# Two hybrid layers on one core: float32 products of constants on TensorE's queue at the seams between stages

## The chip, the cores and the metric

The kernel runs on one core of a Trainium2 chip. The metric is the device time of one execution in microseconds. Each execution is a single launch; the time of a kernel is the median of its runs. PE is TensorE, PEld its weight loads, ACT is ScalarE, DVE is VectorE, POOL is GpSimd, SP issues most of the DMAs.

## What is computed

512 tokens of width 1024 go through two layers and a final norm, all in float32. Cut to its outline, the reference is

```
for l in range(2):
    h = rms_norm(x, norm_mix_g[l])
    proj = h @ w_in[l]                       # 1024 -> 3244, split into four mixers' inputs
    y_a = moba_attention(...)                # 4 heads of 64, causal, blocks of 256
    y_b = mamba2_ssd(...)                    # 4 heads of 64, state 128, chunks of 128
    y_c = mlstm_mixer(...)                   # 4 heads of 64, chunks of 128
    y_d = mla_attention(...)                 # 4 heads, 64 + 32 query dims, 64 value dims
    x = x + concat([y_a, y_b, y_c, y_d]) @ w_out[l]
    h2 = rms_norm(x, norm_ffn_g[l])
    x = x + hier_moe(h2, ...)                # best of 4 groups, best 2 of its 4 experts, width 256
return rms_norm(x, final_norm_g)
```

hier_moe has 16 experts; each token goes to two of them, weighted by the softmax of its group and of the two experts.

## The kernel before

The program is a row of blocks, one after the other: `setup`, then per layer `mixers`, `moe` (which holds `route_and_experts` and `combine`), and at the end `final_norm`. A block has one instruction list per engine. Engines run their lists in order and wait for each other on semaphores; each block ends with a barrier of all engines and a clearing of its semaphores (`clear`, line 204), so no engine begins the next block before the slowest has ended this one. Tokens lie in four tiles of 128.

`setup` loads the inputs and a tile `const` of ten 128x128 constants (identity, two masks, three averaging matrices and others). VectorE computes angles and then normalises the four token tiles (steps h0 to h3, lines 227 and 230); ScalarE makes two sine tables, and VectorE ends with one multiplication of them (line 288). TensorE does nothing here.

`mixers` is an order written out by hand (`schedule`), which all engines follow. TensorE first turns the normalised tokens (32 transposes, line 442) while ScalarE and VectorE split each turned tile into a high and a low part, ScalarE splits the first weights as they arrive by DMA (line 684) and GpSimd makes their low part (line 1108). Then come the projections (each of 24 products, line 431, in three passes high x high, high x low, low x high), the scans and the attention heads. A head has the parts `att_a` (scores), `att_e` (exponentials), `att_b` (the weights are turned on TensorE, line 583, and copied out by ScalarE and VectorE, lines 1054 and 1055) and `att_c` (weights times values). The last head is ("mla", 3); between its `att_b` and its `att_c` VectorE has also to finish and split half of the mixed outputs (`fin_c`, `out_split`, lines 1066 to 1077). Last comes `out`: the output projection of the four token tiles on TensorE, and per tile on VectorE the residual sum (line 1086, step x0 to x3) and the normalisation (lines 227 and 232). TensorE's part ends some microseconds before VectorE's last tile.

`route_and_experts` begins on TensorE with 32 transposes of the normalised tokens (line 1284), the router's product (line 1280, eight float32 products of 512 columns with 20 weights' columns), and four small transposes of the logits (line 1294). VectorE then chooses group and experts in a long serial chain that ends in `either` (line 1477, step "chosen"). TensorE counts places from it (14 products of 16 columns), `find` looks up each expert's token rows with products of two columns, and GpSimd gathers the rows by indirect DMA (line 1271). `turn` transposes the gathered rows of an expert (line 1320), ScalarE and VectorE split them into high and low parts (lines 1388 and 1516), `gate_up` does 24 products, `down` four float32 products of 128x128 by 128x512, which the profile records as eight. The loop on TensorE goes `gate_up(e)`, `turn(e + 1)`, `down(e - 1)`, `find(e + 3)`, `turn_hidden(e)` over the 16 experts. SP loads the weights of the first two experts at the block's start and those of the next only once the first gather has landed.

`combine` gathers each token's two expert rows, adds them on VectorE (lines 1705 and 1708, steps x0 to x3) and normalises (lines 227 and 230) for the next layer. TensorE does nothing there.

The eight PSUM banks are shared by hand: in `mixers`, `claim(b, engine, reader)` makes TensorE wait until the last reader of a bank is done and notes the next one.

Of the kernel before, what the change touches and what calls it, by code (L numbers as in the profile page):

```python
# [30 lines left out]
H = 4  # L31
# [125 lines left out]
def build(nc, A, known):  # L157

    seen = {}
    top = ExitStack()  # L160
    with top:
        def sb(ctx, name, shape, dt=F32):
            return ctx.enter_context(nc.sbuf_tensor(named(name), shape, dt))

        bank = [top.enter_context(nc.psum_tensor(f"bank{i}", [P, 512], F32)) for i in range(8)]
        const = sb(top, "const", [P, len(CONSTS), P])
        C = {n: const[:, i, :] for i, n in enumerate(CONSTS)}
        ident_bf = sb(top, "ident_bf", [P, P], BF16)
        neg_bf = sb(top, "neg_bf", [P, P], BF16)
        ccols = sb(top, "ccols", [P, NCOLS])  # L170
        token_bf = sb(top, "token_bf", [P, NT, 2], BF16)
        order_bf = sb(top, "order_bf", [P, 2, P], BF16)
        cos_t = sb(top, "cos_t", [P, T])
        sin_t = sb(top, "sin_t", [P, T])
        rows1 = sb(top, "rows1", [P, T])
        rows2 = sb(top, "rows2", [P, T])
        pick = sb(top, "pick", [P, 2 * H], F32R)
        par = sb(top, "par", [P, NPAR])
        arena = sb(top, "arena", [P, 8192])

        x_tm = arena[:, 0:4096].rearrange("p (i d) -> p i d", i=NT)
        h_tm = arena[:, 4096:8192].rearrange("p (i d) -> p i d", i=NT)
        ms = sb(top, "ms", [P, 3 * NT])
        eps = sb(top, "eps", [P, 1])

        def pcol(name, i=0):
            return par[:, PARAMS[name][0] + i:PARAMS[name][0] + i + 1]

        setup(nc, A, known, seen, C, const, ident_bf, neg_bf, ccols, token_bf, order_bf, pick, cos_t, sin_t, rows1, rows2, x_tm, h_tm, ms, eps)
        for layer in range(L):  # L190
            NAMED[0] = f"_{layer}"
            mixers(nc, A, known, seen, layer, bank, C, ident_bf, neg_bf, pick, cos_t, sin_t, rows1, rows2, par, pcol,
                   arena, x_tm, h_tm, ms, eps)
            moe(nc, A, known, seen, layer, bank, C, ccols, token_bf, order_bf, par, pcol, x_tm, h_tm, ms, eps)
        NAMED[0] = ""
        final_norm(nc, A, known, seen, h_tm)
    return seen
# [34 lines left out]
        dve.scalar_tensor_tensor(out, x, ms[:, 2 * NT + i:2 * NT + i + 1], gain, ALU.mult, ALU.mult).then_inc(vector.done, vector.step(f"h{i}"))  # L232


def setup(nc, A, known, seen, C, const, ident_bf, neg_bf, ccols, token_bf, order_bf, pick, cos_t, sin_t, rows1, rows2, x_tm, h_tm, ms, eps):

    with ExitStack() as ctx:
        tensor, scalar, vector, gpsimd = steps = engine_steps(nc, ctx, known, "setup")
# [6 lines left out]
        with nc.Block() as block:  # L245
# [9 lines left out]
            @block.gpsimd  # L255
            def _(pool):
                pool.memset(eps[:, :], EPS).then_inc(gpsimd.done, gpsimd.step("eps"))
                pool.memset(rows1[:, :], 0.0).then_inc(gpsimd.done, gpsimd.step())
                pool.memset(rows2[:, :], 0.0).then_inc(gpsimd.done, gpsimd.step())

            @block.vector
            def _(dve):
# [37 lines left out]
        record(seen, steps)  # L300


def mixers(nc, A, known, seen, layer, bank, C, ident_bf, neg_bf, pick, cos_t, sin_t, rows1, rows2, par, pcol,
           arena, x_tm, h_tm, ms, eps):
    plan = schedule()
    with ExitStack() as ctx:
# [80 lines left out]
        with nc.Block() as block:  # L387
# [32 lines left out]
            def _(pe):  # L420
# [155 lines left out]
                def att_b(a):  # L576
                    for n, (b, tiles) in enumerate(((5, [3]), (7, [2, 0]), (5, [1]))):
                        claim(b, (scalar, vector, scalar)[n], f"att_t{n}{a}")
                        for i in tiles:
                            off = 384 if i == 0 else 0  # L580
                            pe.wait_ge(vector.done, vector.at(f"att_p{i}{a}"))
                            for j in range(i + 1):
                                m = pe.transpose(bank[b][:, off + j * P:off + (j + 1) * P],  # L583
                                                 tri[:, a[1] % 2, PACK[NT - 1 - i] + j * P:PACK[NT - 1 - i] + (j + 1) * P], C["ident"])
                        m.then_inc(tensor.done, tensor.step(f"att_t{n}{a}"))

                def att_c(a):
                    kind, h = a
# [60 lines left out]
                def out(_):  # L649
                    pe.wait_ge(vector.done, vector.at("n3"))  # L650
                    pe.wait_ge(vector.done, vector.at("mixed_lo1"))
                    pe.wait_ge(gpsimd.done, gpsimd.at("out_lo1"))
                    pe.wait_ge(scalar.done, scalar.at("att_y('moba', 1)"))
                    for arrived, count in w_out_in:
                        pe.wait_ge(arrived, count)
                    for i in range(NT):
                        claim(2 * i, vector, f"x{i}")
                        claim(2 * i + 1, vector, f"x{i}")
                        for half in range(2):
                            for k in range(KD):  # L660
                                if i + half == 0 and k == 6:
                                    pe.wait_ge(scalar.done, scalar.at("att_y('mla', 1)"))
                                at = (k % 2) * D + half * 512
                                out, tokens, cols = bank[2 * i + half][:, :], slice(i * P, (i + 1) * P), slice(half * 512, half * 512 + 512)
                                if k < KD // 2:
                                    mm(out, mixed_hi[:, k, tokens], out_hi[:, k, cols], k == 0, False)
                                    mm(out, mixed_hi[:, k, tokens], out_lo[:, k, cols], False, False)
                                    m = mm(out, mixed_lo[:, k, tokens], out_hi[:, k, cols], False, False)
                                else:
                                    m = mm(out, mixed[:, k, tokens], w_out_at[k // 2][:, at:at + 512], False, k == KD - 1)  # L670
                        m.then_inc(tensor.done, tensor.step(f"out{i}"))

                do = dict(norm=norm, proj=proj, projT=projT, gate_cols=gate_cols, xdt=xdt_, ssd_a=ssd_a, ssd_b=ssd_b,
                          ml_a=ml_a, ml_b=ml_b, att_a=att_a, att_b=att_b, att_c=att_c, mla_norm=mla_norm, mla_up=mla_up,
# [462 lines left out]
        record(seen, steps)  # L1137


def moe(nc, A, known, seen, layer, bank, C, ccols, token_bf, order_bf, par, pcol, x_tm, h_tm, ms, eps):  # L1140

    with ExitStack() as ctx:
        def sb(name, shape, dt=F32):
# [8 lines left out]
        xe = sb("xe", [P, X_AHEAD, D])  # L1152
# [36 lines left out]
                    nc.all_engine_barrier()  # L1189
            nc.all_engine_barrier()  # L1190
        nc.all_engine_barrier()
        combine(nc, A, known, seen, rows_of, weight, xe, ye, w_gu, x_tm, h_tm, ms, eps)


def route_and_experts(nc, A, known, seen, layer, bank, C, ccols, token_bf, order_bf, par, pcol, B):
# [14 lines left out]
    with ExitStack() as ctx:  # L1210
# [8 lines left out]
        with nc.allow_low_precision(reason="counts below 2 ** 24 are exact in float32 and as integers"), nc.Block() as block:  # L1219
# [57 lines left out]
            def _(pe):  # L1277
# [16 lines left out]
                    m = pe.transpose(bank[1][:, i * NR:(i + 1) * NR], logitsT[0:NR, i * P:(i + 1) * P], C["ident"][0:NR, 0:NR])  # L1294
                m.then_inc(tensor.done, tensor.step("logits"))

                pe.wait_ge(vector.done, vector.at("chosen"))
                for i in range(NT):
                    for j in range(i + 1):
# [5 lines left out]
                def find(e):  # L1305

                    pe.wait_ge(vector.done, vector.at(f"match{e}"))
                    if e:
                        pe.wait_ge(vector.done, vector.at(f"idx{e - 1}"))
                    at = 2 * (e % X_AHEAD)  # L1310
                    for i in range(NT):
                        m = mm(bank[7][:, at:at + 2], match[:, e % 2, i, :], token_bf[:, i, :], i == 0, i == NT - 1)
                    m.then_inc(tensor.done, tensor.step(f"found{e}"))
# [42 lines left out]

                for e in range(X_AHEAD):
                    find(e)
                turn(0)
                for e in range(NE):  # L1360
                    gate_up(e)
                    if e + 1 < NE:
                        turn(e + 1)
                    if e:
                        down(e - 1)
                    if e + X_AHEAD < NE:
                        find(e + X_AHEAD)
                    turn_hidden(e)
# [311 lines left out]
        record(seen, steps)  # L1680


def combine(nc, A, known, seen, rows_of, weight, xe, ye, w_gu, x_tm, h_tm, ms, eps):

    spare = w_gu[:, 0, :, :].rearrange("p a n -> p (a n)").rearrange("p (n d) -> p n d", d=D)
    bufs = [xe[:, 0, :], xe[:, 1, :], ye[:, 0, :], ye[:, 1, :], *(spare[:, i, :] for i in range(4))]
    with ExitStack() as ctx:
        tensor, scalar, vector, gpsimd = steps = engine_steps(nc, ctx, known, "combine")
        got = [ctx.enter_context(nc.semaphore(named(f"result_in{n}"))) for n in range(2 * NT)]
        with nc.Block() as block:  # L1690
            @block.gpsimd
            def _(pool):
                for i in range(NT):
                    for c in range(2):
                        n = 2 * i + c
                        pool.indirect_dma_start(bufs[n], None, A["y"], bass.IndirectOffsetOnAxis(ap=rows_of[:, c, i:i + 1], axis=0)).then_inc(got[n], 16)
                for n in range(2 * NT):
                    pool.wait_ge(got[n], 16)
                forget(pool, *got)
# [144 lines left out]
```

## Time and profile before

| | us |
|---|---|
| median of 3 runs (lowest, highest) | 1165.08 (1164.36, 1165.24) |
| profiled execution, own time | 1165.01 |
| its span, first to last instruction | 1163.3 |
| PE busy | 990.1 (85% of the span) |
| VectorE, ScalarE, GpSimd busy | 647.5, 518.5, 248.8 |
| mean granted TensorE clock | 0.933 |

The profile is of one execution. The page cuts the span into 40 slices of 29 us and gives for each engine the busy share in tenths, and in one row the clock that TensorE was granted, in tenths of full speed. Stretches of any length can be asked for the same figures. A timeline merges like neighbouring instructions of an engine and gives in brackets how long the engine stood idle before them and what ended that. Ends of matmuls are modelled, so that the time from one start to the next is the better measure of a product in a row. "PEq" is TensorE's own sequencer, which stands for the barrier here.

### The profile page before, as it was taken

Reading aid. Unit: us, or ns where it says so; the run is one execution under the profiler, and the core shown is the slowest. Engines: PE = TensorE matmul, PEld = TensorE weight load, DVE = VectorE, ACT = ScalarE, POOL = GpSimd, SP = SyncE. Lnnn points to the kernel's source line nnn. Section 1 sums busy time; section 2 is a strip of 40 time slices with the busy share of each in tenths; the row PEclk is TensorE's granted clock in tenths of the full one; section 3 lists DMA queues with packets and bytes.
Section 4 is the critical chain, followed back from the end, with each engine's and each line's share of the span. In section 5 each row is a group of like instructions: output and inputs, shape, how many; then the busy total and the mean of one; then the engine's idle time right before and its main releaser. Section 6 shows DMA issues by size and latency. Waiting matters only on the chain. (4 is left out here: it accounts for less than half of the span.)

```text
span 1163.3 us, 12020 instructions
## 1 busy us (share of the span) xinstructions
PE 990.1 (85%) x4264; PEld 683.3 (59%) x4265; DVE 647.5 (56%) x955; ACT 518.5 (45%) x886; POOL 248.8 (21%) x188
## 2 busy tenths in 40 slices
PE   2999999997895699999189999999979849999960
PEld 2787676554463566666077867665546526777630
DVE  5795245535313577776459824545451246777736
ACT  5536433636103365664264463354441126555622
POOL 1454223106000211110244331430410010111002
PEclk9999999999997699999689999999989869999985
DMA  5437111102107889994562720220030288999925
GB/s 191 173 101 262 40 55 70 72 1 76 52 1 280 330 314 412 416 417 182 181 223 77 248 109 19 73 89 21 1 127 0 77 331 325 410 407 412 369 74 217
DMA packets 50782, 210.42 MB, mean 181 GB/s; under 512 B 4256, under 2 KB 18848, under 8 KB 34336
## 3 DMA queue, kind: packets, MB, share of 16 engines
q1 hardware_dynamic: 43808, 184.45, 41.2%
q0 software_dynamic: 6912, 25.17, 5.9%
q8 instruction: 36, 0.59, 0.2%
q14 instruction: 26, 0.21, 0.1%
HBM read 171.85 MB, written 37.75 MB: 180 GB/s over the span
## 5 line engine op out<-in xcount | busy, mean ns | idle before, releaser
L1511 DVE TENSOR_TENSOR gu_lo<-w_gu,gu_hi 128x2048 fp32r<-128x2048 f32 x64 | 146.5, 2291 | 89.0 <-ACT gu_hi L1383 89.0
L1108 POOL TENSOR_TENSOR w_lo<-ring,w_hi 128x512 fp32r<-128x512 f32 x104 | 140.0, 1357 | 240.3 <-ACT w_hi L684 240.3
L431 PE MATMUL bank<-hT_hi,w_hi 128*128 128x512 f32 x416 | 171.1, 411 | 10.1 <-ACT conv L684 5.5
L431 PE MATMUL bank<-hT_hi,w_lo 128*128 128x512 f32 x416 | 162.7, 391 | 0.0
L431 PE MATMUL bank<-hT_lo,w_hi 128*128 128x512 f32 x416 | 162.6, 391 | 0.0
L1383 ACT ACTIVATE gu_hi<-w_gu 128x2048 fp32r<-128x2048 f32 x64 | 122.3, 1913 | 76.8 <-PE bank L1280 76.8
L1280 PE MATMUL bank<-w_down,hidT 128*128 128x512 f32 x256 | 115.4, 593 | 1.5 <-ACT hidT L1408 1.5
L1280 PE MATMUL bank<-gu_hi,xT_hi 128*128 128x512 f32 x256 | 105.8, 413 | 6.4 <-DVE xT_lo L1516 6.4
L1271 POOL DMA_INDIRECT xe<-h,idx x32 | 41.8, 1306 | 298.2 <-DVE ye L1578 214.6
L1280 PE MATMUL bank<-gu_lo,xT_hi 128*128 128x512 f32 x256 | 102.6, 401 | 0.0
L1280 PE MATMUL bank<-gu_hi,xT_lo 128*128 128x512 f32 x256 | 102.4, 400 | 0.0
L431 PEld LDWEIGHTS bank<-hT_hi,w_hi 128*128 128x128 f32 x416 | 78.5, 189 | 33.2 <-issue 8.0
L431 PEld LDWEIGHTS bank<-hT_lo,w_hi 128*128 128x128 f32 x416 | 78.5, 189 | 18.3 <-issue 3.3
L431 PEld LDWEIGHTS bank<-hT_hi,w_lo 128*128 128x128 f32 x416 | 78.4, 188 | 16.8
L431 PE MATMUL bank<-arena 128*64 128x512 f32 (+3 forms) x192 | 66.3, 487 | 13.7 <-DVE arena L1055 10.3
L219 ACT ACTIVATE arena<-arena 128x1024 f32<-128x1024 f32 x20 | 21.1, 1055 | 124.8 <-DVE arena L1086 89.1
L684 ACT ACTIVATE w_hi<-ring 128x512 fp32r<-128x512 f32 x104 | 63.7, 626 | 26.3 <-PE bank L431 23.2
L1280 PEld LDWEIGHTS bank<-w_down,hidT 128*128 128x128 f32 x256 | 46.3, 190 | 48.0 <-issue 45.9
L900 DVE SCALAR_TENSOR_TENSOR conv<-raw,par,conv 128x512 f32<-128x512 f32 x60 | 67.5, 1125 | 2.1
L1280 PEld LDWEIGHTS bank<-gu_hi,xT_hi 128*128 128x128 f32 x256 | 49.8, 195 | 17.7 <-DVE xT_lo L1516 8.2
L684 ACT ACTIVATE arena<-bank 128x256 f32<-128x256 f32 (+2 forms) x60 | 30.2, 510 | 64.1 <-PE bank L583 52.6
L431 PEld LDWEIGHTS bank<-arena 128*64 128x64 f32 (+1 forms) x192 | 28.1, 166 | 50.2 <-issue 44.1
(245 smaller groups left out, 1649.6 us busy)
## 6 DMA issues: line engine op xcount, KB each, us to landing
w_gu<-in_w_moe SPq DMA_DIRECT2D x64, 1024.0 KB, 11.5
w_down<-in_w_moe SPq DMA_DIRECT2D x32, 1024.0 KB, 8.0
ring<-in_w_in SPq DMA_DIRECT2D x24, 1024.0 KB, 4.9
y<-ye SPq DMA_DIRECT2D x32, 512.0 KB, 7.0
y<-zeros SPq DMA_DIRECT2D x2, 5120.0 KB, 20.6
residual<-arena SPq DMA_DIRECT2D x2, 2048.0 KB, 12.0
ring<-in_w_out SPq DMA_DIRECT2D x4, 1024.0 KB, 4.9
arena<-residual SPq DMA_DIRECT2D x2, 2048.0 KB, 7.9
```

The lines of the kernel that those rows point to most:

```text
L219: act.activation(scratch, x, ACT.Square, accum_out=ms[:, i:i + 1]).then_inc(scalar.done, scalar.step())
L431: return pe.matmul(out, lhsT, rhs, start=start, stop=stop, skip_group_check=True)
L684: act.activation(out, src, func, **kw).then_inc(scalar.done, scalar.step(name))
L900: ins = dve.scalar_tensor_tensor(cv[name], src(j), pcol("conv_w", 4 * n + j), cv[name], ALU.mult, ALU.add)
L1108: pool.tensor_tensor(w_lo[:, n % 2, HALF[part], :], ring[:, slot % 2, HALF[part], at:at + P], w_hi[:, n % 2, HALF[part], :].bitcast(F32), ...
L1271: pool.indirect_dma_start(xe[:, at, :], None, A["h2"], bass.IndirectOffsetOnAxis(ap=idx1[:, at:at + 1], axis=0)).then_inc(xe_in[at], 16)
L1280: return pe.matmul(out, lhsT, rhs, start=start, stop=stop, skip_group_check=True)
L1383: act.activation(w_hi[:, part, :], w_gu[:, e % GU_AHEAD, part, :], ACT.Copy).then_inc(scalar.done, scalar.step(f"w_hi{part}{e}"))
L1511: tt(w_lo[:, part, :], w_gu[:, e % GU_AHEAD, part, :], w_hi[:, part, :].bitcast(F32), ALU.subtract).then_inc(vector.done, vector.step(f"w_ ...
```

## The change

A helper issues a number of float32 products of the constants: the identity as weights, the first four constants side by side as the 512 columns, into a PSUM bank whose result nobody reads. It is called at seven places of the program text, always on TensorE's queue: in `setup` (3 products, after the constants' DMA and step h1), after `att_b` of the last head (4), after `out` (4, behind a wait for x0), between the logits' transposes and the wait for "chosen" (6), after the first three `find` (4), after `turn(0)` (2), and in `combine` (4, behind a wait for x2). `setup` and `combine` thereby get a TensorE list. The rest of the diff hands `bank` and `const` through. The core of it:

```diff
+def keep_warm(pe, bank, const, times):
+
+    for _ in range(times):
+        pe.matmul(bank[:, :], const[:, 0, :], const[:, 0:4, :].rearrange("p n c -> p (n c)"), start=True, stop=True, skip_group_check=True)
...
+            @block.tensor
+            def _(pe):
+                pe.wait_ge(constants_in, 16)
+                pe.wait_ge(vector.done, vector.at("h1"))
+                keep_warm(pe, bank[0], const, 3)
...
                         m.then_inc(tensor.done, tensor.step(f"att_t{n}{a}"))
+                    if a == ("mla", H - 1):
+                        claim(2, scalar, f"att_e{a}")
+                        keep_warm(pe, bank[2], const, 4)
...
                         m.then_inc(tensor.done, tensor.step(f"out{i}"))
+                    pe.wait_ge(vector.done, vector.at("x0"))
+                    keep_warm(pe, bank[0], const, 4)
...
                 m.then_inc(tensor.done, tensor.step("logits"))
 
+                keep_warm(pe, bank[2], B["const"], 6)
                 pe.wait_ge(vector.done, vector.at("chosen"))
...
                 for e in range(X_AHEAD):
                     find(e)
+                keep_warm(pe, bank[3], B["const"], 4)
                 turn(0)
+                keep_warm(pe, bank[3], B["const"], 2)
                 for e in range(NE):
                     gate_up(e)
...
+            @block.tensor
+            def _(pe):
+                pe.wait_ge(vector.done, vector.at("x2"))
+                keep_warm(pe, bank[0], const, 4)
+
             @block.gpsimd
             def _(pool):
                 for i in range(NT):
```

## Rows read from the trace of the kernel before

**Rows 1.** The page's slices: PE's busy tenths and the granted clock.

```profile
PE   2999999997895699999189999999979849999960
PEclk9999999999997699999689999999989869999985
```

**Rows 2.** Stretches: length, busy (count) of PE, PEld, DVE, ACT, POOL; clock, DMA.

```profile
277.94:280.12 2.18, 2.18 (x8) 0.98 (x8) 0.63 (x3) 2.16 (x9) 0.00 (x0) 1.00 0.00 0
298.13:301.80 3.67, 3.67 (x9) 1.36 (x9) 1.72 (x2) 0.00 (x0) 0.00 (x0) 0.62 0.02 4
356.56:363.01 6.45, 6.45 (x32) 6.28 (x32) 2.08 (x3) 2.12 (x4) 0.07 (x1) 0.55 0.87 312
377.49:381.06 3.57, 1.30 (x26) 1.01 (x26) 2.45 (x7) 0.00 (x0) 0.19 (x1) 0.50 0.38 158
389.13:393.11 3.98, 3.98 (x9) 3.15 (x10) 0.55 (x1) 0.00 (x0) 0.00 (x0) 0.50 1.00 398
399.85:403.35 3.50, 3.50 (x8) 2.75 (x9) 2.82 (x3) 0.93 (x2) 0.00 (x0) 0.51 1.00 421
411.63:421.79 10.16, 10.16 (x48) 7.12 (x48) 7.38 (x9) 6.05 (x8) 1.26 (x1) 1.00 0.88 325
...
1126.80:1150.80 24.00, 0.00 (x0) 0.00 (x0) 13.49 (x16) 7.06 (x13) 9.67 (x8) 0.50 0.53 183
```

**Rows 3.** PE's timeline: start, length, what, and the idle time before it.

```profile
277.94 2.34 PE L431 MATMUL bank<-arena 128*64 128x512 f32 x8 [0.97 <-issue]
...
298.13 3.74 PE L431 MATMUL bank<-arena 128*64 128x512 f32 x8 [4.11 <-DVE arena L1055]
...
356.56 6.53 PE L1284 MATMUL bank<-const,arena 128*128 128x128 f32 x32 [5.15 <-PEq L204]
...
377.49 0.54 PE L1280 MATMUL bank<-either,order_bf 128*128 128x16 bf16 x14 [6.34 <-DVE either L1477]
...
385.15 1.97 PE L1320 MATMUL bank<-const,xe 128*128 128x128 f32 x8 [4.09 <-DMA xe<-h,idx]
389.13 0.80 PE L1280 MATMUL bank<-gu_hi,xT_hi 128*128 128x512 f32 x1 [2.01 <-DVE xT_lo L1516]
...
412.18 0.40 PE L1280 MATMUL bank<-gu_hi,xT_lo 128*128 128x512 f32 x1
...
416.98 0.39 PE L1280 MATMUL bank<-gu_hi,xT_lo 128*128 128x512 f32 x1
417.21 1.03 PE L1320 MATMUL bank<-const,xe 128*128 128x128 f32 x8
418.08 3.60 PE L1280 MATMUL bank<-w_down,hidT 128*128 128x512 f32 x8
421.51 0.24 PE L1280 MATMUL bank<-token_bf,match 128*128 128x2 bf16 x4
...
864.80 3.71 PE L431 MATMUL bank<-arena 128*64 128x512 f32 x8 [2.94 <-DVE arena L1055]
```

**Rows 4.** VectorE's timeline at the ends of the blocks.

```profile
13.19 0.75 DVE L230 TENSOR_SCALAR arena<-arena,ms 128x1024 f32<-128x1024 f32 x1
...
18.18 0.48 DVE L288 TENSOR_SCALAR sin_t<-sin_t,ccols 128x512 f32<-128x512 f32 x1 [0.74 <-ACT sin_t L298]
...
354.47 1.28 DVE L232 SCALAR_TENSOR_TENSOR arena<-arena,ms,qT 128x1024 f32<-128x1024 f32 x1
...
577.39 1.28 DVE L1708 SCALAR_TENSOR_TENSOR arena<-w_gu,sm,arena 128x1024 f32<-128x1024 f32 x1
...
583.80 0.75 DVE L230 TENSOR_SCALAR arena<-arena,ms 128x1024 f32<-128x1024 f32 x1
```

**Rows 5.** ScalarE's timeline at the start of layer 1's mixers.

```profile
590.14 1.15 ACT L684 ACTIVATE w_hi<-ring 128x512 fp32r<-128x512 f32 x2 [0.33 <-DMA ring<-in_w_in]
```

**Rows 6.** Stretches before the first gather: the DMA share and rate stand last.

```profile
376.00:378.00 2.00, 0.51 (x14) 0.45 (x14) 1.33 (x12) 0.20 (x1) 0.00 (x0) 0.50 1.04 434
...
380.00:382.00 2.00, 0.49 (x8) 0.38 (x8) 1.57 (x7) 0.00 (x0) 1.11 (x1) 0.50 0.00 0
```

More of the change, by code:

```diff
@@ L187, in pcol @@
             return par[:, PARAMS[name][0] + i:PARAMS[name][0] + i + 1]
-        setup(nc, A, known, seen, C, const, ident_bf, neg_bf, ccols, token_bf, order_bf, pick, cos_t, sin_t, rows1, rows2, x_tm, h_tm, ms, eps)
+        setup(nc, A, known, seen, bank, C, const, ident_bf, neg_bf, ccols, token_bf, order_bf, pick, cos_t, sin_t, rows1, rows2, x_tm, h_tm, ms, eps)
         for layer in range(L):
             NAMED[0] = f"_{layer}"
-            mixers(nc, A, known, seen, layer, bank, C, ident_bf, neg_bf, pick, cos_t, sin_t, rows1, rows2, par, pcol,
+            mixers(nc, A, known, seen, layer, bank, const, C, ident_bf, neg_bf, pick, cos_t, sin_t, rows1, rows2, par, pcol,
                    arena, x_tm, h_tm, ms, eps)
-            moe(nc, A, known, seen, layer, bank, C, ccols, token_bf, order_bf, par, pcol, x_tm, h_tm, ms, eps)
+            moe(nc, A, known, seen, layer, bank, const, C, ccols, token_bf, order_bf, par, pcol, x_tm, h_tm, ms, eps)
         NAMED[0] = ""
@@ L232, in normalise, with setup @@
         dve.scalar_tensor_tensor(out, x, ms[:, 2 * NT + i:2 * NT + i + 1], gain, ALU.mult, ALU.mult).then_inc(vector.done, vector.step(f"h{i}"))
-def setup(nc, A, known, seen, C, const, ident_bf, neg_bf, ccols, token_bf, order_bf, pick, cos_t, sin_t, rows1, rows2, x_tm, h_tm, ms, eps):
+def keep_warm(pe, bank, const, times):
+    for _ in range(times):
+        pe.matmul(bank[:, :], const[:, 0, :], const[:, 0:4, :].rearrange("p n c -> p (n c)"), start=True, stop=True, skip_group_check=True)
+def setup(nc, A, known, seen, bank, C, const, ident_bf, neg_bf, ccols, token_bf, order_bf, pick, cos_t, sin_t, rows1, rows2, x_tm, h_tm, ms, eps):
     with ExitStack() as ctx:
@@ L300, in setup, with mixers @@
         record(seen, steps)
-def mixers(nc, A, known, seen, layer, bank, C, ident_bf, neg_bf, pick, cos_t, sin_t, rows1, rows2, par, pcol,
+def mixers(nc, A, known, seen, layer, bank, const, C, ident_bf, neg_bf, pick, cos_t, sin_t, rows1, rows2, par, pcol,
            arena, x_tm, h_tm, ms, eps):
@@ L1137, in mixers, with moe @@
         record(seen, steps)
-def moe(nc, A, known, seen, layer, bank, C, ccols, token_bf, order_bf, par, pcol, x_tm, h_tm, ms, eps):
+def moe(nc, A, known, seen, layer, bank, const, C, ccols, token_bf, order_bf, par, pcol, x_tm, h_tm, ms, eps):
     with ExitStack() as ctx:
@@ L1191, in moe @@
         nc.all_engine_barrier()
-        combine(nc, A, known, seen, rows_of, weight, xe, ye, w_gu, x_tm, h_tm, ms, eps)
+        combine(nc, A, known, seen, bank, const, rows_of, weight, xe, ye, w_gu, x_tm, h_tm, ms, eps)
 def route_and_experts(nc, A, known, seen, layer, bank, C, ccols, token_bf, order_bf, par, pcol, B):
@@ L1680, in one_pass, with combine @@
         record(seen, steps)
-def combine(nc, A, known, seen, rows_of, weight, xe, ye, w_gu, x_tm, h_tm, ms, eps):
+def combine(nc, A, known, seen, bank, const, rows_of, weight, xe, ye, w_gu, x_tm, h_tm, ms, eps):
     spare = w_gu[:, 0, :, :].rearrange("p a n -> p (a n)").rearrange("p (n d) -> p n d", d=D)
```

## The prediction

> **What bounds the kernel now.** I read the slices of the page first: TensorE (PE) is busy nearly everywhere, with dips that repeat once per layer, and the row of its granted clock dips in the same slices and a little after them [rows 1]. So the time is PE's, and what is lost sits at the seams between stages, where PE waits for a chain on other engines and then works at less than full clock. The next view is the table of stretches [rows 2]: the second column is PE's busy time, and the figure after POOL's is the clock. The steady expert turn runs 10.16 us at 1.00. At the seams the same kinds of work run lower: the last attention product of a layer at 0.62 against 1.00 for an earlier head, the 32 transposes that open the expert stage at 0.55, the row look-ups and the first gate-and-up products at 0.50, those of the second expert at 0.51. The levels are 1.2 and 2.4 GHz, so a figure between means that the clock changed inside the stretch. Third, PE's own timeline gives for each seam how long PE stood still and who ended it [rows 3]. The second layer repeats all this 566.6 us later.
>
> A product that nobody reads pays only if PE is idle while it runs, and if the work behind it then finds the higher clock. Each seam is costed by these two questions.
>
> **The price of a product.** Each product is float32, 128x128 by 128x512, as is one of the expert's down products. Four of those, which the profile records as eight, run from 418.08 to the next row at 421.51 [rows 3], inside the stretch at 1.00: 3.43 us, so 0.86 us each at full clock. At the low level no row has this form alone; eight transposes took 1.97 us at 385.15, between two stretches at 0.50, and 1.03 us at 417.21, inside the one at 1.00 [rows 2, 3], so I take twice, 1.72 us. These are the two bounds everywhere below. They add 3 products once, and 4 + 4 + 6 + 4 + 2 + 4 = 24 per layer: 51 products, 44 us at full clock, most of which has to vanish in waits. Nothing is removed and no transfer moves; each product and each new wait stands on PE's queue alone, ahead of the useful instruction named in its seam.
>
> **Seam by seam.**
>
> *Last attention head (4 products, twice).* PE waited 4.11 us in layer 0 and 2.94 us in layer 1 for VectorE's copy of the turned weights, line 1055 [rows 3]. Its clock is high when the wait begins, so the products cost 3.43: hidden in layer 0, 0.49 too long in layer 1, where the queued product is the attention output itself. That output takes 3.74 and 3.71 us; the same form at clock 1.00 took 2.34 [rows 2, 3]. Result: -1.40 in layer 0, -1.37 + 0.49 = -0.88 in layer 1, together -2.3. What follows, the output projection, is PE-bound, so this counts.
>
> *Output projection to expert stage (4, twice).* The wait on x0 is long satisfied when PE gets there. PE stops at about 351.4 (the 356.56 row less its idle time); VectorE's last normalisation ends at 354.47 + 1.28 = 355.75 and only then the barrier opens [rows 3, 4]. At full clock the products end at 354.8, hidden by 0.9 us. Then 32 transposes: 6.45 us now (356.56 to 363.01); at full clock, 32 times 0.87 / 8 (417.21 to the next row at 418.08) is 3.48. Gain 2.97 per layer. The router products and the serial VectorE chain after them start that much earlier and keep their lengths. The row shows more: only transposes ran in that stretch, yet the mean of 0.55 means that the clock came up inside it [rows 2].
>
> The Trainium skill, in "TensorE: Matmul & The Clock Gate", Part 4 (PE-mode transpose), says that the transpose mode does not count as TensorE activity in the same way and that the full clock does not engage for it. It speaks against this seam: by it the clock would drop again under the transposes. The trace disagrees: a clock that rose under transposes alone is in the row. By the page this seam would give little, and the sum would be some 6 us smaller.
>
> *Choice of experts (6, twice).* PE waits 6.34 us for the chain that ends in "either" [rows 3]. Six products at full clock are 5.2 us, and they start right behind the router at full clock: hidden by 1.1 us. At the low clock they would be 10.3 and hold back the placement products, the look-ups and the gather by 4 us.
>
> *Gather of the first rows (4, twice).* Between the choice and this point PE does only 1.30 us of tiny products in 3.57 us, at 0.50 [rows 2]. I expect the clock to fall there again, even after the six products. The wait to be filled is 4.09 us [rows 3], and what stands behind the products is the turning of the first gathered rows. Bounds: 3.43 (hidden) and 6.86 (2.8 too long). Both rows with such work behind a low clock, the transposes at 0.55 and the products at 0.51, show it coming back under the work, so I take the middle, 5.15: 1.05 too long. The turning then runs at full clock, 1.03 instead of 1.97: -0.94.
>
> *First expert (2, twice).* The wait for the low halves of the turned rows is 2.01 us [rows 3]; two products at full clock are 1.72: hidden, at the low clock 1.4 too long. Then the 24 gate-and-up products: nine of them fill the 3.98 us from 389.13 to 393.11 at 0.50 [rows 2]. At full clock 21 steps took 4.80 (412.18 to 416.98), 0.229 each, so nine take 2.06: -1.92. From here on the turns are bound by PE at 10.16 us, so a shift stays.
>
> Per layer from the expert stage's start: -2.97 + 1.05 - 0.94 - 1.92 = -4.78; both layers -9.6.
>
> *Second expert.* No product is placed there; PE waits 3.3 us in bits, and the clock fell for about eight products (3.50 us at 0.51), 1.6 us lost. The shift may or may not move this out of the way: 0 to -1.6 per layer. The nearest row is the fall itself in both layers, so I take a quarter: -0.8 in all.
>
> *Set-up and combine (3 once, 4 twice).* In the set-up they start at 13.19 + 0.75 = 13.94 and last 2.6 to 5.2, until 16.5 to 19.1; VectorE ends at 18.18 + 0.48 = 18.66. In combine x2 is ready at 577.39 + 1.28 = 578.67 and they last 3.4 to 6.9, until 582.1 to 585.5, while VectorE ends at 583.80 + 0.75 = 584.55 [rows 4]. PE had been idle at 0.50 through such a stretch [rows 2], so they start low. Cost at the barrier: 0 to 0.5 and 0 to 1.0 each; I take 0.3 + 0.2 + 0.2 = 0.7. Gain: none. The transposes that follow are not what is late: ScalarE's first weight split waits for the weight DMA [rows 5], and the first projection needs it; after the second combine no PE work follows.
>
> **Sum.** -2.3 - 9.6 - 0.8 + 0.7 = -12.0. The profiled execution took 1165.01 us, 1163.3 of it span; the median of the runs shown, 1165.08, is the same within 0.1. Forecast: 1153.0 us. The bounds give, with every product hidden and the second expert fast, -2.3 - 11.7 - 3.2 = -17.2, and with the gather's products fully low and every barrier late, -2.3 - 6.1 + 2.5 = -5.9. Inside the mixers the clock dips at a few other places that the change moves but doesn't touch, worth some 1.6 us each either way; they widen the range only.
>
> **Rivals.**
>
> *The gather eats it.* The look-ups come 3 us earlier, towards the weight loads: the DMA share is 1.04 at 376 to 378 and 0.00 at 380 to 382 [rows 6]. If the first rows still arrive at 385.15, the transposes' 2.97 is lost, but the gather's products are hidden. Per layer -0.94 - 1.92 = -2.86: 1165.0 - 2.3 - 5.7 - 0.8 + 0.7 = 1156.9. Against it: the loads end between the two rows, and the gather's data, absent up to 382, would come after that even 3 us earlier. Chance 0.15.
>
> *The transposes drop the clock.* Under 6.5 us of transposes and nothing else it would fall again after the products. No gain at the opening of the expert stage, the rest as forecast: 1153.0 + 5.9 = 1158.9. Against it is the 0.55 row. Chance 0.07. It is what the rule of the Trainium skill weighed above would give.
>
> *The products don't hold the clock: slower.* Half of what they multiply is the identity and masks. If such products run at 1.72 us, PE's in-order queue holds the useful work back at every seam: 2.75 + 3.92 at the attention head, 2.5 twice before the barrier (351.4 + 6.86 against 355.75), 4.0, 2.8 and 1.4 twice each in the expert stage, 0.5 + 2 x 1.0 at set-up and combine, 30.6 us in all: 1195.6. It turns from gain to loss when a product costs more than about 1.1 us on average (the first waits divided by their products give 1.03, 1.09 and 1.06). Against it: the transposes multiply with the identity too, and the clock rose under them. Chance 0.06.
>
> *It doesn't do what it says*: the clock falls in the short rests after the products as before, and hidden products change nothing: about 1165, within 0.2%. Against it: the rests left are short, except at the gather (0.9 us and the barrier before the expert stage, 1.1 us in the choice). Chance 0.08.
>
> **Chances.** Forecast 0.64, with a range of its own from 1148 to 1157. A measurement of this kernel tells about 0.2%, 2.3 us, from no change. The first two rivals are faster as well: 0.64 + 0.15 + 0.07 = 0.86 faster, 0.08 same, 0.06 slower. The range 1148 to 1160 takes in the forecast and the two faster rivals and leaves out the other 0.14 and some of the forecast's tails.
>
> **What would show it.** The transposes of the expert stage at about 3.5 us with clock 1.00; attention output at 2.3; the turning at 1.0 and the first 24 gate-up products at 5.5. The choice's wait must still end on VectorE and the barrier of the output projection too. At the gather the wait should end on PE's own products, not on the DMA; if it ends on the DMA at an unshifted distance from the barrier, the first rival holds. At set-up and combine the last to arrive at the barrier may be PE. I am wrong if the clock in these stretches is as before, or if PE's products end each wait.

## The result and the profile after

| us | before | after |
|---|---|---|
| median | 1165.08 (1161.99 to 1168.39) | 1159.99 (1153.19 to 1163.94) |
| runs | 17 | 17 |
| profiled execution, own time | 1165.01 | 1157.45 |
| its span | 1163.3 | 1155.6 |
| mean granted clock | 0.933 | 0.965 |

The ratio is 0.995 (95%: 0.9934 to 0.9967): faster by 5.1 us, where 12.0 were forecast. The two profiles differ by 7.6 us. The runs of the changed kernel go with their mean clock: the shortest, 1153.19 us, had 0.968, the longest, 1163.94 us, 0.956.

The page's slices of after, for [rows 1]:

```profile
PE   3999999998899899999289999999879989999952
PEclk9999999999999999999699999999999999999985
```

The dips of the clock inside the layers are gone from the slices, so what is missing of the gain can't be read from slices of 29 us. The table of stretches of after shows the seams, for [rows 2] (PE's busy time, then PEld, DVE, ACT, POOL; clock, DMA share, GB/s):

```profile
298.05:301.50 3.45, 3.45 (x10) 1.33 (x8) 3.42 (x6) 0.38 (x1) 0.00 (x0) 1.00 0.16 63
302.32:304.58 2.26, 2.26 (x8) 0.98 (x8) 1.72 (x2) 0.00 (x0) 0.00 (x0) 1.00 0.00 0
359.35:362.96 3.61, 3.61 (x32) 3.44 (x33) 2.08 (x3) 2.12 (x4) 0.07 (x1) 1.00 0.75 283
389.46:395.04 5.58, 5.58 (x24) 4.57 (x25) 1.12 (x2) 2.51 (x2) 0.00 (x0) 1.00 1.00 412
...
23.93:27.13 3.20, 0.00 (x1) 0.03 (x1) 1.97 (x4) 2.62 (x5) 1.37 (x2) 0.83 0.93 270
27.13:32.89 5.76, 5.76 (x14) 4.50 (x15) 2.41 (x4) 2.81 (x6) 3.65 (x3) 0.50 1.02 417
...
589.06:592.67 3.61, 3.61 (x9) 2.83 (x10) 2.41 (x4) 2.54 (x5) 2.12 (x2) 0.53 0.97 395
```

The first four lines are what the products were to bring: the four products in 3.45 us, the last attention product in 2.26 us instead of 3.67, the 32 transposes in 3.61 instead of 6.45, the first expert's 24 products in 5.58 where its first nine alone had taken 3.98, all at 1.00. The other three lines have no counterpart in [rows 2]. They are the start of the mixers: a stretch with no TensorE work, and behind it, in both layers, the first projection at half the clock. TensorE's timeline there, first of before, then of after (start, length, what, and in brackets the idle time ahead and its releaser):

```profile
19.44 6.13 PE L442 MATMUL bank<-const,arena 128*128 128x128 f32 x32 [19.44 <-PEq L204]
26.68 0.47 PE L431 MATMUL bank<-hT_hi,w_hi 128*128 128x512 f32 x1 [1.11 <-issue]
```

```profile
14.16 5.33 PE L238 MATMUL bank<-const 128*128 128x512 f32 x6 [14.16 <-DVE arena L230]
20.25 3.68 PE L454 MATMUL bank<-const,arena 128*128 128x128 f32 x32 [0.75 <-PEq L204]
27.13 0.76 PE L443 MATMUL bank<-hT_hi,w_hi 128*128 128x512 f32 x1 [3.20 <-issue]
27.69 0.63 PE L443 MATMUL bank<-hT_lo,w_hi 128*128 128x512 f32 x1
...
582.40 3.69 PE L454 MATMUL bank<-const,arena 128*128 128x128 f32 x32 [1.31 <-PEq L204]
589.06 0.59 PE L443 MATMUL bank<-hT_hi,w_hi 128*128 128x512 f32 x1 [2.98 <-issue]
```

Behind the three products of the set-up the 32 transposes shrink from 6.13 to 3.68 us. That the clock is the reason is read from these lengths, since the clock's row gives 1.00 for this stretch in both profiles. But the first projection waits for weights, not for the transposes: SP issues their transfer only behind the barrier, ScalarE's split of them waits for it, and the first of GpSimd's two low parts, each half of the merged row, ends at about 27.0 us, just ahead of the projection:

```profile
25.05 1.15 ACT L701 ACTIVATE w_hi<-ring 128x512 fp32r<-128x512 f32 x2 [0.58 <-DMA ring<-in_w_in]
25.76 2.51 POOL L1125 TENSOR_TENSOR w_lo<-ring,w_hi 128x512 fp32r<-128x512 f32 x2 [5.42 <-ACT w_hi L701]
```

The block begins 0.81 us later than before, and the projection 0.45 us. So the idle time ahead of it grows from 1.11 to 3.20 us, and in layer 1 from 0.41 to 2.98. The clock falls in the rest of layer 0, and in layer 1 within 0.3 us of the projection's start; products that took 0.40 us take 0.63. That was read only after the result, and is the theory that the runs test: **the hole**. The rival is that the products at the ends cost only the late barrier, and that the rest of the missing gain is the falls of the clock inside the mixers, which lie elsewhere in each execution.

### The profile page after: what moved, and what is told of

Same layout as the page of the kernel before. It is cut to its first block and busy times, and to the rows that moved or that the text cites. A ratio compares the mean times of both kernels' runs of the same rounds, so it can differ in the third digit from the quotient of the medians.

```text
span 1155.6 us, 12225 instructions
## 1 busy us (share of the span) xinstructions
PE 1023.8 (89%) x4366; PEld 687.6 (60%) x4367; DVE 648.7 (56%) x955; ACT 519.2 (45%) x886; POOL 249.3 (22%) x188
## 5 line engine op out<-in xcount | busy, mean ns | idle before, releaser
L238 PE MATMUL bank<-const 128*128 128x512 f32 x102 | 56.7, 708 | 56.5 <-DVE arena L1733 42.3
L443 PEld LDWEIGHTS bank<-hT_hi,w_hi 128*128 128x128 f32 x416 | 79.6, 191 | 38.3 <-issue 12.6
L238 PEld LDWEIGHTS bank<-const 128*128 128x128 f32 x102 | 22.1, 227 | 82.9 <-DVE arena L1733 43.9
L443 PE MATMUL bank<-arena 128*64 128x512 f32 (+3 forms) x192 | 60.8, 455 | 9.6 <-issue 4.1
## 6 DMA issues: line engine op xcount, KB each, us to landing
residual<-arena SPq DMA_DIRECT2D x2, 2048.0 KB, 12.4
```

Source lines behind the costliest of these rows:

```text
L238: pe.matmul(bank[:, :], const[:, 0, :], const[:, 0:4, :].rearrange("p n c -> p (n c)"), start=True, stop=True, skip_group_check=True)
L443: return pe.matmul(out, lhsT, rhs, start=start, stop=stop, skip_group_check=True)
```

## The experiments

The kernel before ran beside each: 1164.46 us in the first four (23 runs), 1164.55 in the next four (23), 1164.79 in the last four (11). Ratios are to it.

**The ends alone, and all but the ends.** e1_no_ends is the change without its lists in `setup` and `combine`; e2_only_ends is the kernel before with these two and nothing else.

```diff
-            @block.tensor
-            def _(pe):
-                pe.wait_ge(constants_in, 16)
-                pe.wait_ge(vector.done, vector.at("h1"))
-                keep_warm(pe, bank[0], const, 3)
...
-            @block.tensor
-            def _(pe):
-                pe.wait_ge(vector.done, vector.at("x2"))
-                keep_warm(pe, bank[0], const, 4)
```

> The change without its products in the set-up and in combine; the other five places stay. Theory H (a hole is opened): those products let the 32 transposes that open the mixers run at full clock, TensorE then stands still for about 3 us before the first projection instead of 1.1 us, and the clock falls under that projection, which is 0.53 to 0.50 of full for 3.6 to 5.8 us in the profile after; with the late barriers (0.8 us in the set-up, 0.6 us at the end) the end products cost 2 to 6 us. Expected without them: 1154 to 1158, against a median of 1160.0 with them. Rival R (only the barrier was late): the clock dips there by chance as it does elsewhere, and what is missing of the forecast gain lies in other dips; expected 1158.6, that is 1.4 us faster and no more. Under H the first projections run at 1.00 in both layers.

> The kernel before with only the products in the set-up and in combine added. Theory H: slower than before by 2 to 6 us, 1167 to 1171; the first projection behind the transposes starts at low clock in at least one layer. Rival R: slower by the late barriers alone, 1165.5 to 1166.5, which can't be told from 1165.1.

Measured: e1 1155.98 us, ratio 0.9924 (0.9904 to 0.9944); e2 1167.22 us, ratio 1.0029 (1.0011 to 1.0047). Without its ends the change measures 4.0 us less, though the interval of its ratio still touches that of the whole change (0.9934 to 0.9967); the ends alone make the kernel before slower, by 2.8 us between the medians. In e2's stretches, the first two lines, the first projections of both layers lie under the fall, as in after (in layer 1 the fall comes 1.0 us behind the projection's start at 596.24 us). In e1's, the other two, they do not: in layer 0 its 32 transposes take 5.39 us, and the idle time behind them is 1.43 us:

```profile
27.19:30.60 3.41, 3.13 (x8) 2.48 (x9) 2.69 (x4) 2.82 (x5) 2.31 (x3) 0.50 0.97 399
597.21:600.62 3.41, 3.41 (x9) 2.64 (x8) 1.44 (x3) 1.51 (x3) 2.52 (x3) 0.50 1.02 422
```

```profile
26.25:32.00 5.75, 5.75 (x25) 4.77 (x26) 2.41 (x4) 3.17 (x7) 4.66 (x4) 1.00 1.00 413
587.02:592.00 4.98, 4.97 (x22) 4.15 (x23) 2.41 (x4) 3.15 (x6) 4.05 (x4) 1.00 1.01 410
```

**The hole filled.** e3_plug is the whole change with three more products behind the transposes of `norm`.

```diff
                         free[k] = vector, f"hT{k}"
+                    pe.wait_ge(vector.done, vector.at("hT0"))
+                    keep_warm(pe, bank[0], const, 3)
```

> The whole change, with three more products in each layer's mixers, behind the 32 transposes and a wait for the first split tile, where TensorE stands still before the first projection. They are 2.6 us at full clock and the hole is 3.2 and 3.0 us, so they are hidden. Theory H: the clock stays up through the first projection in both layers, 1.7 to 4.6 us faster than the change: 1155.5 to 1158.5. Rival R: as the change, 1160, or slower if the products delay the first projection.

Measured: 1157.65 us, ratio 0.9928 (0.9902 to 0.9954). TensorE's timeline and the stretch behind it:

```profile
20.30 3.68 PE L454 MATMUL bank<-const,arena 128*128 128x128 f32 x32 [0.75 <-PEq L204]
23.82 2.74 PE L238 MATMUL bank<-const 128*128 128x512 f32 x6
27.16 0.47 PE L443 MATMUL bank<-hT_hi,w_hi 128*128 128x512 f32 x1 [0.60 <-issue]
```

```profile
26.70:32.50 5.80, 5.33 (x24) 4.43 (x24) 2.72 (x4) 3.63 (x7) 4.84 (x5) 1.00 1.00 409
```

With something to do in the hole TensorE keeps its clock, and the projection that starts at the same time, 27.16 us, runs at 1.00. In layer 1, where 1.62 us of rest are left, it runs at 1.00 as well. So it is the idle time that lowers the clock, and neither the barrier nor the place. That is shown for the clock in the profile; for the time it is not, as the 2.3 us below the changed kernel's median are less than the falls are worth, and the intervals overlap. In the profiled execution layer 1 gives 1.2 us back, because ScalarE's first weight split waits 1.61 us for its DMA (0.37 in after); why that transfer came later, no run shows.

**The gather's products.** e4_no_gather is the change without the four products ahead of `turn(0)` and the two behind it.

```diff
-                keep_warm(pe, bank[3], B["const"], 4)
                 turn(0)
-                keep_warm(pe, bank[3], B["const"], 2)
```

> The change without the four products ahead of the first turning and the two behind it. The turning then starts when the gather lands, 1.2 us earlier, but at low clock: it takes 1.97 instead of 0.93 us and the first gate-up products lose 1.9 us. Theory of the prediction: 1.5 to 1.9 us per layer slower than the change, 1163 to 1164. Rival (the gather is what is late and the products there are worth nothing): 1160.

Measured: 1162.35 us, ratio 0.9988 (0.9971 to 1.0005), 2.4 us above the change by the medians, 4.4 by the ratios. The forecast's own terms for these six, +1.05 - 0.94 - 1.92, make 3.6 us in two layers; the intervals don't tell these figures apart, but their edges, 0.9967 and 0.9971, just part a gain from none. In its profile the turning takes 1.97 us again, as in [rows 3], and most of the first expert's first nine products 0.63 us, where after has 0.40.

**One seam alone.** e5_only_out is the kernel before with the products behind `out` and no others.

```diff
+                    pe.wait_ge(vector.done, vector.at("x0"))
+                    keep_warm(pe, bank[0], const, 4)
```

> The kernel before with one seam only: the four products behind the output projection in both layers. If each seam pays what the two profiles show for it (2.84 and 2.82 us under the transposes of the expert stage), and nothing takes it back later, this is 5.7 us below before: 1158 to 1160, ratio about 0.995, with the transposes at a clock of 1.00 and the placement products 2.8 us earlier in each layer. If the gather took it back (the look-ups run earlier into the weight loads), the rows would still land where they landed and the time would be within 0.1% of before. If a seam is worth only the half of what it shows, as the sum of the change came out, about 1161.5.

Measured: 1160.2 us, ratio 0.9954 (0.9936 to 0.9972): 4.4 us by the medians; its interval, 3.3 to 7.5 us, takes in the 5.7 us that the two seams show. Its timeline:

```profile
352.81 3.60 PE L238 MATMUL bank<-const 128*128 128x512 f32 x8
358.12 3.69 PE L1292 MATMUL bank<-const,arena 128*128 128x128 f32 x32 [1.72 <-PEq L204]
361.74 7.04 PE L1288 MATMUL bank<-w_gu,w_rt 128*20 128x512 f32 x16
...
376.21 0.55 PE L1288 MATMUL bank<-either,order_bf 128*128 128x16 bf16 x14 [6.34 <-DVE either L1485]
...
384.02 1.97 PE L1328 MATMUL bank<-const,xe 128*128 128x128 f32 x8 [4.23 <-DMA xe<-h,idx]
```

From the transposes to the placement products are 18.09 us, 20.93 in the kernel before. The first rows still land 7.81 us behind these (7.66 before), so the gather moves with the look-ups and eats next to nothing. In [rows 2] the transposes after this seam had 0.55; behind the products they keep 1.00 all the way, though 1.72 us of the 5.15 us of idle time are still there.

**The gather divided otherwise.** e6_gather3 is e1 with one of the gather's four products moved ahead of the look-ups, where TensorE waits for VectorE's "match".

```diff
+                keep_warm(pe, bank[3], B["const"], 1)
                 for e in range(X_AHEAD):
                     find(e)
-                keep_warm(pe, bank[3], B["const"], 4)
+                keep_warm(pe, bank[3], B["const"], 3)
                 turn(0)
```

> e1_no_ends with the gather's four products divided otherwise: one between the placement products and the look-ups, where TensorE waits 1.51 us, and three ahead of the first turning instead of four. If the four are simply too many for their wait (in the changed kernel the first turning came 8.91 us behind the placement products, in the kernel before 7.66), the turning comes back to about 7.7 us and the first gate-and-up products to about 11.0 (12.01 in the changed kernel): 1 us per layer, 1153.5 to 1155 against e1's 1156.0. If the clock falls under fewer products and the gate-and-up products lose it again, no gain or a loss: 1156 to 1158.

Measured: 1152.16 us (1151.07 to 1153.71), ratio 0.9885 (0.9867 to 0.9904): this beats both kernels, and only e9 and e10 below, which don't differ from it, are as fast. First the timeline of after, then that of e6:

```profile
377.45 0.51 PE L1297 MATMUL bank<-either,order_bf 128*128 128x16 bf16 x14 [1.00 <-DVE either L1497]
...
380.85 5.38 PE L238 MATMUL bank<-const 128*128 128x512 f32 x8
386.36 1.09 PE L1338 MATMUL bank<-const,xe 128*128 128x128 f32 x8
```

```profile
372.55 0.51 PE L1291 MATMUL bank<-either,order_bf 128*128 128x16 bf16 x14 [0.99 <-DVE either L1492]
372.92 1.10 PE L238 MATMUL bank<-const 128*128 128x512 f32 x2
...
375.96 4.49 PE L238 MATMUL bank<-const 128*128 128x512 f32 x6
380.35 1.09 PE L1332 MATMUL bank<-const,xe 128*128 128x128 f32 x8
```

In after the turning came 8.91 us behind the placement products and stood behind PE's own four; in e6 7.80. The three still lose clock (4.49 us for what takes 2.6), but they now end about when the rows land: in the kernel before the turning, which waited for the rows, came 7.66 us behind the placement products. From these to the first expert e6 has 10.90 and 10.80 us in the two layers, e1 11.65 and 11.38: 1.3 us in all. The medians of e6 and e1 lie 3.8 us apart, and where the other 2.5 us come from is not shown: the two profiled spans differ by 1.4 us, and the interval of e1 touches that of e6.

**Products inside the mixers.** e7_mixer_waits is e1 with products in four waits of the mixers; e8_all adds e6's division to it.

```diff
                     claim(b, scalar, name)
+                    if name == "C0":
+                        keep_warm(pe, bank[b], const, 2)
...
                     kind, h = a
+                    if kind == "mla" and h < H - 1:
+                        last_engine, last_reader = free[0]
+                        pe.wait_ge(last_engine.done, last_engine.at(last_reader))
+                        keep_warm(pe, bank[0], const, 1)
```

> e1_no_ends and, inside the mixers, two products in the 2.9 us for which TensorE waits before the projection C0, and one each before the last step of the first three mla heads, where it waits 0.8 to 2.0 us. If the drops of the clock that fall there at other places in each execution (57, 616, 781 and 828 us in e1's profile, each costing some 1.7 us) come from these waits, the drops behind C0 and at 828 go and the time is 2 to 4 us below e1's 1156.0: 1152 to 1154, with runs closer together. If the drops have nothing to do with these waits, it is e1's time plus what the single products hold back: 1156 to 1158.

> e6_gather3 and e7_mixer_waits in one kernel. If both of their reasons hold, their gains add, since they lie in different stages: 1150 to 1152, ratio about 0.988. If neither holds, 1156 to 1159.

Measured: 1167.35 us, ratio 1.0016 (1.0003 to 1.003), and 1163.91 us, ratio 0.9995 (0.9982 to 1.0007). Both theories missed, by the edit's own fault, which e7's timeline shows:

```profile
276.96 1.88 PE L437 MATMUL bank<-conv,const 128*128 128x512 f32 x4
284.77 2.08 PE L238 MATMUL bank<-const 128*128 128x512 f32 x2 [5.92 <-ACT rs L701]
286.77 1.84 PE L437 MATMUL bank<-arena 128*64 128x512 f32 x2
```

The product for the second mla head needs bank 0, whose last reader is a step that ScalarE reaches late. TensorE stands 5.92 us for a product that nobody reads, and the clock falls in that wait, to 0.50 from 282 us on. The question itself was left to the next run.

**Two waits without that stall, and the second expert.** e9_two_waits is e6 with the products before C0 and before the first mla head only; e10_second is e6 with one product ahead of the first `turn_hidden`.

```diff
+                    if (kind, h) == ("mla", 0):
...
+                    if e == 0:
+                        keep_warm(pe, bank[5], B["const"], 1)
                     pe.wait_ge(vector.done, vector.at(f"hidden{e}"))
```

> e6_gather3 with those products of e7_mixer_waits whose waits were short: two before the projection C0 and one before the last step of the first mla head. The product ahead of the second mla head stays out: in e7 it stood behind a wait for a late reader of bank 0, and TensorE lost 5.9 us per layer there. If the drops of the clock behind C0 and near the first mla head come from these two waits, they are gone and the time is 1 to 3 us below e6: 1149 to 1151.5. If they come and go for other reasons, within 1 us of e6: 1151.5 to 1153.5.

> e6_gather3 and one product into bank 5 in the 1.07 us for which TensorE waits ahead of the first turn_hidden. In e6 the clock then falls under eight products of the second expert (392.98 to 396.39 us at half) in both layers, 1.7 us each. If this wait and the 0.9 us behind it are what lowers it, the drop goes and the time is 2 to 3.4 us below e6: 1149 to 1150.5. If the drop only moves to another place, no change: 1151.5 to 1153.

Measured: 1151.58 us, ratio 0.989 (0.9867 to 0.9913), and 1151.6 us, ratio 0.9885 (0.9861 to 0.9909): neither differs from e6. In e10's profile the second expert does run at 1.00, where e6 had a fall:

```profile
397.33:403.00 5.67, 5.65 (x24) 4.36 (x25) 3.64 (x4) 2.84 (x3) 0.94 (x1) 1.00 1.00 423
```

```profile
392.98:396.39 3.41, 3.41 (x10) 2.63 (x9) 2.96 (x3) 0.29 (x2) 0.24 (x1) 0.50 1.00 423
```

But e9, without that product, has no fall there either (1.00 from 394.33 to 400.00 us), and e10's profiled execution lost more in the mixers: from the first projection to the output projection it took 277.47 and 275.92 us in the two layers, e6's 273.23 and 274.71. Whether these falls can be held off one by one stays open; these runs show no gain from trying.

**The ends put back, and the attention head taken out.** e11_ends_back is the whole change with e6's division of the gather, that is, e6 plus the ends; e12_no_head is e6 without the four products behind the last `att_b`.

```diff
-                    if a == ("mla", H - 1):
-                        claim(2, scalar, f"att_e{a}")
-                        keep_warm(pe, bank[2], const, 4)
```

> The change whole, with set-up and combine, and only the gather's products divided as in e6_gather3. By the theory that the products in set-up and combine cost some 4 us (late barriers and a hole before the first projection under which the clock falls): 1155 to 1158, 3 to 5 us above e6 in the same job. By the prediction's own term for them, 0.7 us above e6: 1152.5 to 1153.5.

> e6_gather3 without the four products behind the last attention head. If they pay the 1.40 and 1.37 us that the two profiles show for the attention output, this is 2.3 to 3 us above e6: 1154.5 to 1155.5. If the clock would have held there anyway after the other changes, the same as e6: 1152 to 1153.

Measured: e11 1157.12 us, ratio 0.9931 (0.991 to 0.9952), 5.0 us above e6 with intervals that don't meet; e12 1156.64 us, ratio 0.9933 (0.9909 to 0.9957). On this base the ends cost 5.0 us between the medians; e1 had put them at 4.0 on the whole change and e2 at 2.8 on the kernel before. e11's profile has the fall again in both layers:

```profile
27.12:32.59 5.47, 5.47 (x13) 4.30 (x14) 2.41 (x4) 2.54 (x5) 3.64 (x3) 0.50 1.02 421
588.99:592.38 3.39, 3.39 (x8) 2.74 (x9) 2.41 (x4) 2.53 (x5) 1.59 (x2) 0.50 0.99 406
```

Over all profiles, the four kernels with products at the ends and an empty hole (after, e2, e4, e11) have it in both layers; none of the others has it in either. The rest ahead of the first projection is 2.98 to 3.37 us in these eight cases and 0.31 to 2.04 us in the twenty others. For the attention head, e12's own profile shows its last products again at 0.62 and 0.68:

```profile
298.94:302.59 3.65, 3.65 (x8) 1.36 (x8) 1.73 (x2) 0.00 (x0) 0.00 (x0) 0.62 0.01 4
860.32:863.58 3.26, 3.26 (x9) 1.36 (x9) 1.73 (x2) 0.00 (x0) 0.00 (x0) 0.68 0.02 5
```

Against the 2.26 us of after these are 1.4 and 1.0 us, together 2.4. The medians say 4.5, but the intervals reach down to about half a microsecond; that the head pays is shown, its size is the profile's.

## Why the prediction missed

Its terms against the two profiles, in us. The third column is the time between two starts on TensorE, before to after, in layer 0 and layer 1; the fourth is what that makes in each. The row of the set-up and combine is worked out below it.

| term | forecast | from start to start | measured |
|---|---|---|---|
| last attention head | -2.3 | last product to projection: 3.67 to 2.26, 3.64 to 2.27 | -1.41, -1.37 |
| output projection to expert stage | -5.9 | transposes to router: 6.45 to 3.61, 6.44 to 3.61 | -2.84, -2.83 |
| choice of experts | 0 | router to placement products: 14.48 to 14.49, 14.48 to 14.49 | +0.01, +0.01 |
| gather and turning | +0.2 | placement products to first expert: 11.64 to 12.01, 11.55 to 11.66 | +0.37, +0.11 |
| first expert | -3.8 | first to second expert: 10.72 to 8.88, 10.75 to 8.90 | -1.84, -1.85 |
| second expert | -0.8 | second to third: 11.78 to 10.48, 11.73 to 11.79 | -1.30, +0.06 |
| set-up and combine | +0.7 | first projection and last barrier, see below | +0.45, +2.88, +1.70, +0.56 |
| the rest of the span | 0 | | -0.3 |
| sum | -12.0 | | -7.6 |

**The step that failed** is "Set-up and combine": the cost was looked for at the barrier alone ("I take 0.3 + 0.2 + 0.2 = 0.7"), and the sentence behind it, "Gain: none. The transposes that follow are not what is late", stopped one step short. It is true, and it is the reason for the loss: work that is made faster ahead of a start that doesn't move leaves a hole of about the same size. [rows 5] had the fixed start in it, and the stretch of transposes that was costed for the expert stage is here as well. By length and clock, the 5.76 us at 0.50 cost half of themselves, 2.88, and the 3.61 us at 0.53 cost 0.47 of themselves, 1.70. The late start adds 0.45. The combine's late barrier, feared at 0 to 1.0, doesn't show where layer 1 begins: its transposes start 2.93 us earlier in a kernel whose experts end 2.74 us earlier. It shows behind the second combine, where TensorE's four products outlast VectorE: from VectorE's last normalisation to the next block's first transfer are 1.29 us, 0.73 before, which is the 0.56. Together these are 5.6 us where 0.7 were forecast, near the 5.0 between the medians of e11 and e6.

The rest is small only as a sum. Between the first projection and the output projection, the terms of the table left out, layer 0 took 0.9 us more than before and layer 1 1.7 us less.

**What held**, as the seams of the two profiles show it: the other terms sum to -12.6 as forecast (-12.7 before rounding) and to -12.9 as measured. The price of a product at full clock, 0.86 us, is in 3.45 us for four. The choice's wait still ends on VectorE. Layer 1's products behind the last head were to be 0.49 us too long for their wait; they weren't, as TensorE stood another 0.68 us behind them. Two terms were choices between bounds, and that they came near is in part luck. The gather's products took about the middle: the turning came 1.25 and 1.04 us later and was 0.88 and 0.92 shorter. The fall under the second expert, taken at a quarter, went away in layer 0 and stayed in layer 1.

**What was too small in it** is the sentence that the falls inside the mixers "widen the range only". The medians give less than the seams. e1, the change without its ends, is 8.5 us below the kernel before, and by its interval 6.5 to 11.2, where the terms left in it make -12.7. Its profiled execution, at 1152.73 us, was a short one among its runs; that of after lies 2.5 us below its median. e6 is 12.4 us below, but its gather is divided otherwise, so that it doesn't bear out the sum. The missing 3 to 4 us of e1 lie in no seam of the table; the falls inside the mixers are the likely place, as the runs of one kernel spread over some 11 us, but only one execution of each kernel has a trace, and no run shows it. The median of after, 1159.99 us, is at the end of a range that reached to 1160.

**The rivals.** "The gather eats it" falls by e5: the rows land as far behind the look-ups as before. "The transposes drop the clock" falls by the stretch from 359.35 to 362.96 us: 32 transposes and nothing else, at 1.00. The Trainium skill, in "TensorE: Matmul & The Clock Gate", Part 4 (PE-mode transpose), has the full clock not engage for them; here the measurement decides against it. "The products don't hold the clock" falls by their 0.86 us, and "it doesn't do what it says" by the seams. The mechanism by which the change lost something was none of the rivals.

## To carry to other kernels

Filling a wait pays where, once the work behind it is faster, the next work can start earlier too. Where that next work waits for something else, a faster stage ahead of it only moves the idle time, and here the clock of what followed fell. So ask of each seam what the next useful instruction waits for, and if it is a transfer, put filler straight ahead of it, as e3 does, or leave it out, as e1 and e6 do. A filler's own wait for its bank is a wait on the queue like any other: take a bank whose reader is long done.

## What the runs showed of the hardware beside that

- Behind 2.98 to 3.37 us of TensorE without work, after 32 transposes at full clock, the first projection ran at half the clock (after, e2, e4 and e11, both layers). The fall came in the rest (layer 0 of after) or up to 1.0 us behind it (layer 1 of e2). With the same stretch filled to 0.60 us of rest (e3) it ran at 1.00.
- Falls to half the clock come at other places of the mixers in each profile, as from 60.20 to 63.61 us in after. Under the second expert such a fall cost 1.3 us (11.80 us to the third expert in layer 0 of e6, 10.48 in e10). Products in two waits of the mixers and one ahead of the second expert's (e9, e10) did not shorten the median. Several runs are needed to see a seam of 2 us in this kernel.
- The first products behind a rest are priced by the clock they find: three in the set-up, behind 14 us of rest, lasted 5.18 us (from 14.16 to 19.34), 1.73 each, twice the 0.86 that they take in the seams. The clock's row gives 1.00 for this stretch at the start of the program; the lengths contradict it.
